# Moving the places of a search and a cached attention among the picks of an expert gather

## The chip, the cores and the metric

One core of one Trainium2 chip. The metric is the device time of one execution in microseconds (us); lower is better. PE is TensorE, DVE VectorE, ACT ScalarE, POOL GpSimd, SP SyncE.

## What is computed

One decoder layer, float32, for a prompt of 1024 tokens and 8 cached sequences of 8 new tokens. The part that matters here is the last: output projection and gated residual, a norm, and the PEER retrieval over 128 x 128 single-neuron experts.

```python
mix = jnp.concatenate([hA.reshape(B, T, W_A), att.reshape(B, T, W_B)], axis=-1).astype(x.dtype) @ w_out
x = x + gate1 * mix
h2 = rmsnorm(x, norm2_g) * (1 + scale2) + shift2
x = x + gate2 * peer(h2, peer_wq, peer_keys, peer_u, peer_v)
# inside peer, per block of tokens
qh = (xblk @ w_q).reshape(PEER_BLOCK, PEER_HEADS, 2, PEER_DQ // 2)
s = jnp.einsum('nhpd,pkd->nhpk', qh, sub_keys).astype(jnp.float32)
sv, si = lax.top_k(s, K)                                  # K = 16
cand = (sv[:, :, 0, :, None] + sv[:, :, 1, None, :]).reshape(PEER_BLOCK, PEER_HEADS, K * K)
cidx = (si[:, :, 0, :, None] * N_SUBKEYS + si[:, :, 1, None, :]).reshape(PEER_BLOCK, PEER_HEADS, K * K)
fv, fpos = lax.top_k(cand, K)
eidx = jnp.take_along_axis(cidx, fpos, axis=-1)
gate = jax.nn.softmax(fv, axis=-1)
act = jax.nn.gelu(jnp.einsum('nd,nhkd->nhk', xblk, u_tab[eidx]), approximate=False)
return jnp.einsum('nhk,nhkd->nd', (gate * act).astype(xblk.dtype), v_tab[eidx])
```

The new tokens of the cached sequences also attend to 2048 cached positions each; that attention is spread over the same loop.

## The kernel before

The program has four stages; the first three (conditioning, input projection with the matrix memory, prompt attention) take some 900 us and are not touched. Stage 3 is the rest.

Stage 3 runs ten turns, `tile(i, n)`: first the search for token tile 0 alone, then for i = 0 to 7 the picks of tile i together with the search for tile n = i+1, and at last the 64 packed picks of the cached sequences' tokens. All engines run the same loop over c = 0 to 127, each its own part of it. Order is fixed by the program: an engine does, at each c, first the work of pick c, then `search(n, c)`, then `sample(i, c)`, and waits where it stands.

- The pick: GpSimd issues an indirect gather of one expert row (2 x 1024 numbers) for each of 128 tokens into slot c % 6 of a ring (line 1314) once the sum of pick c-6 is done. VectorE multiplies the first half with h2 and adds up (line 1685, called the dot). ScalarE makes gelu(dot), times gate, and spreads it on a diagonal (lines 1505, 1506, 1509; four diagonals in turn). TensorE multiplies the diagonal with the slot's second half and accumulates (line 1424, the sum); this frees the slot.
- The search: transposes of the mixed rows (C_TURN), their copies on ScalarE (C_TURNED), the output product in 8 parts (C_OUT, line 1344), x1 on VectorE in two halves (C_X1, lines 1545 and 1548), Square, Ln and Exp for the norm on ScalarE (C_SQ, line 1451 on), h2 on VectorE (C_H2), transposes of h2 (C_TURN2). Then 16 rounds j, one per 4 positions: two halves of a query product on TensorE (line 1362), its copy on ScalarE (line 1459), the score on TensorE (line 1372), and on VectorE a copy (line 1566) and the 16 best of 128 (`best`, five instructions and their waits); after each odd round the 256 candidates of a head are merged and their 16 best taken in two parts. Then the places are turned into expert numbers (C_PLACE, 12 instructions over 128 x 1024 values on VectorE, one per position; the gate's Exp on ScalarE, line 1462) and handed over (C_EARLY for the first 64 picks, after the loop for the rest).
- The attention: 84 steps, one per 8 picks from c = 24 on, 12 per tile, in tiles i = 0 to 6. A step uses one 0.5 MB chunk of keys (K) or values (V). The S_ constants say how many positions after the step's place each engine takes its part; a pair of sequences has 21 steps, with one long Exp on ScalarE (line 1485) after its 10 key steps.
- SyncE's queue loads the next tile's rows (mix, x, gate1), after the transposes the norm's gain, after x1 the shift and stores x1 (line 1273), then the chunks.

The constants that give the places:

```python
C_TURN, C_TURNED, C_OUT, C_X1, C_SQ, C_H2, C_TURN2 = 1, 4, 7, 14, 20, 23, 27
C_Q, C_QCOPY, C_SCORE, C_BEST = 33, 37, 39, 43
C_PLACE = 107
C_EARLY = 122
```

Of the kernel before, what the change touches and what calls it, by code (L numbers as in the profile page):

```python
# [50 lines left out]
HEADS = 8  # L51
# [1082 lines left out]
C_TURN, C_TURNED, C_OUT, C_X1, C_SQ, C_H2, C_TURN2 = 1, 4, 7, 14, 20, 23, 27  # L1134
C_Q, C_QCOPY, C_SCORE, C_BEST = 33, 37, 39, 43
C_PLACE = 107
C_EARLY = 122
# [4 lines left out]
S_BIASED, S_TOP, S_EXP, S_COPY, S_VALUE, S_BLOCKS, S_SQUARE, S_NORM = 3, 4, 5, 1, 2, 6, 8, 11  # L1142
# [4 lines left out]
def stage3(nc, block, sig, mem, psum, const, ins, outs, scratch):  # L1147
# [172 lines left out]
    def _(pe):  # L1320
        ident = const["ident"]

        def search(n, c):
# [30 lines left out]
            j, phase = divmod(c - C_Q, 4)  # L1354
# [10 lines left out]
            j, phase = divmod(c - C_SCORE, 4)  # L1365
            if c >= C_SCORE and j < 2 * HEADS and phase == 0:
                pe.wait_ge(sig["q"], 2 * HEADS * n + j + 1)
                if j == 0:
                    pe.wait_ge(sig["keys_in"], 16)
                if j >= 2:  # L1370
                    pe.wait_ge(sig["found"], 2 * HEADS * n + j - 1)
                nc.tensor.matmul(psum[:, 3 + j % 2, 0:NKEY], q_t[:, j % 2], keys_t[:, j % 2], start=True, stop=True).then_inc(sig["s_ps"], 1)  # L1372

        def sample(i, c):

            step = step_at(i, c + 2)
# [9 lines left out]
            if not step or step[3] == "V":  # L1386
                step = step_at(i, c - S_VALUE)
                if not step or step[3] == "K":
                    return
# [49 lines left out]
    def _(act):  # L1439
# [3 lines left out]
        def search(n, c, chain):  # L1443
            for first, at in ((0, C_TURNED), (2, C_TURN2 + C_TURNED - C_TURN)):
                if c in (at, at + 1):
                    half = c - at
                    act.wait_ge(sig["turned_ps"], 4 * n + first + half + 1)
                    a.activation(turned[:, 4 * half:4 * half + 4], psum[:, (2, 5)[half]].rearrange("p (k t) -> p k t", k=4), ACT.Copy).then_inc(sig["turned"], 1)  # L1448
            if c == C_SQ:
                act.wait_ge(sig["x1"], n + 1)  # L1450
                chain.link(a.activation(h2_next, x1, ACT.Square, accum_out=ss))
                chain.link(a.activation(ln, ss, ACT.Ln, scale=1.0 / D, bias=eps))
                a.activation(rs, ln, ACT.Exp, scale=-0.5).then_inc(sig["rms2"], 1)
            j, phase = divmod(c - C_QCOPY, 4)
            if c >= C_QCOPY and j < 2 * HEADS and phase == 0:
                act.wait_ge(sig["q_ps"], 2 * HEADS * n + j + 1)
                if j >= 2:
                    act.wait_ge(sig["s_ps"], 2 * HEADS * n + j - 1)
                a.activation(q_t[:, j % 2], psum[:, 5, j % 4 * P:j % 4 * P + P], ACT.Copy).then_inc(sig["q"], 1)
            if c == C_PLACE + 2:  # L1460
                act.wait_ge(sig["gate_arg"], n + 1)
                a.activation(gate_next, gate_next, ACT.Exp).then_inc(sig["gate_exp"], 1)
# [10 lines left out]
        def sample(i, c):  # L1473

            step = step_at(i, c - S_COPY)
# [6 lines left out]
            step = step_at(i, c - S_EXP)  # L1482
# [3 lines left out]
            step = step_at(i, c - 4)  # L1486
# [3 lines left out]
            step = step_at(i, c - S_SQUARE)  # L1490
# [41 lines left out]
    def _(dve):  # L1532
        v = nc.vector

        def search(n, c, chain):
# [25 lines left out]
            j, phase = divmod(c - C_BEST, 4)  # L1561
            if c >= C_BEST and j < 2 * HEADS and phase == 0:
# [6 lines left out]
            if c >= C_BEST and j < 2 * HEADS and phase >= 2 and j % 2 == 1:  # L1569
# [68 lines left out]
        def sample(i, c):  # L1638

            step = step_at(i, c - S_BIASED)  # L1640
# [8 lines left out]
            step = step_at(i, c - S_TOP)  # L1649
# [7 lines left out]
            step = step_at(i, c - S_BLOCKS)  # L1657
# [11 lines left out]
            step = step_at(i, c - S_NORM)  # L1669
# [119 lines left out]
```

## Time and profile before

| | |
|---|---|
| median of 3 runs | 4099.87 us (4098.4 to 4103.59) |
| profiled execution, its own time | 4099.87 us |
| its span, first to last instruction | 4098.0 us |
| TensorE, VectorE, ScalarE, GpSimd busy | 3361.7, 2409.5, 1494.2, 1213.3 us |
| moved by DMA | 1392.18 MB, of it 1175.62 MB by the gathers' queue |

The rows further down use these forms. A line of the waits names the engine and line that waited, what released it, the total in us, the times, and the longest. A line of a timeline gives start and duration in us, engine, line, instruction, and in brackets the idle time before it with what ended it. A line by stretches gives the stretch and its length, then the busy time and number of instructions of TensorE, its weight loads, VectorE, ScalarE and GpSimd, the granted clock of TensorE as a share of full speed, the busy share of the DMA engines, and GB/s.

### The profile page before, as it was taken

What the parts mean: (1) busy time and instruction counts of PE and PEld (TensorE: products, weight loads), DVE (VectorE), ACT (ScalarE), POOL (GpSimd) and SP (SyncE); (2) the same over time, 40 slices, a digit from 0 to 9 for tenths busy, and PEclk for the clock granted to TensorE, in tenths of its full rate; (3) what the DMA queues carried; (4) which work ended last, traced back from release to release, by engine and by line L of the source; (5) the groups of instructions that cost most, each with busy time, mean ns of one, the idle gap of its engine ahead of it and who ended that gap; (6) DMA issues with size and microseconds to landing.
All of it is one profiled execution on the core that took longest, in us unless ns stands there. A gap on an engine that the chain in (4) does not pass through costs nothing. (4 is left out here: it accounts for less than half of the span.)

```text
span 4098.0 us, 38801 instructions
## 1 busy us (share of the span) xinstructions
PE 3361.7 (82%) x12560; PEld 1703.6 (42%) x12560; DVE 2409.5 (59%) x5583; ACT 1494.2 (36%) x4321; POOL 1213.3 (30%) x1157
## 2 busy tenths in 40 slices
PE   4999995774788789778878987896888789689877
PEld 2666663354344235334423433442343344235322
DVE  0455553446467557746764774676577457647844
ACT  0243343561333333433333333333333333333333
POOL 0000001100333343333334333343333334334433
PEclk8899997897999999989999999999999999899999
DMA  7244555622999999999999999999999999999998
GB/s 302 94 162 151 195 184 149 242 92 101 370 419 413 383 404 418 409 370 418 419 375 401 408 419 368 411 419 379 403 406 414 362 419 419 362 363 417 414 373 367
DMA packets 202644, 1392.18 MB, mean 340 GB/s; under 512 B 25526, under 2 KB 26358, under 8 KB 57410
## 3 DMA queue, kind: packets, MB, share of 16 engines
q0 software_dynamic: 164064, 1175.62, 70.9%
q1 hardware_dynamic: 36362, 197.92, 13.2%
q10 hardware_dynamic: 2016, 16.16, 1.0%
q8 instruction: 100, 1.64, 0.2%
q14 instruction: 102, 0.84, 0.1%
HBM read 1362.56 MB, written 98.33 MB: 356 GB/s over the span
## 5 line engine op out<-in xcount | busy, mean ns | idle before, releaser
L1424 PE MATMUL psum<-mem 128*128 128x512 f32 x4352 | 2149.5, 624 | 487.7 <-ACT mem L1509 483.5
L1685 DVE CUSTOM_DVE_ANT_0 mem<-mem 128x1024 f32<-128x1024 f32 x1088 | 1329.9, 1222 | 1063.1 <-DMA mem<-in_experts,mem 1051.4
L1314 POOL DMA_INDIRECT mem<-in_experts,mem x1088 | 1173.5, 1079 | 2130.2 <-PE psum L1424 1817.3
L1424 PEld LDWEIGHTS psum<-mem 128*128 128x128 f32 x4352 | 773.8, 194 | 1535.5 <-ACT mem L1509 800.3
L1505 ACT ACTIVATE mem<-mem 128x1 f32<-128x1 f32 x1088 | 220.4, 203 | 1809.8 <-DVE mem L1685 1808.9
L1509 ACT ACTIVATE mem<-mem 128x128 f32<-128x128 f32 x1088 | 436.6, 401 | 36.5
L1362 PEld LDWEIGHTS psum<-mem 128*128 128x128 f32 x2304 | 301.8, 193 | 128.9 <-issue 124.0
L541 PE MATMUL psum<-mem 128*128 128x512 f32 (+3 forms) x864 | 338.6, 542 | 2.1 <-DVE mem L664 1.2
L1506 ACT ACTIVATE mem<-mem 128x1 f32<-128x1 f32 x1088 | 320.5, 295 | 36.2
L1362 PE MATMUL psum<-mem 128*128 128x128 f32 x2304 | 305.1, 277 | 2.4 <-ACT mem L1448 0.7
L541 PEld LDWEIGHTS psum<-mem 128*128 128x128 f32 (+1 forms) x864 | 148.5, 189 | 163.0 <-issue 161.4
L443 POOL DMA_DIRECT2D qkv_rows<-mem x9 | 5.1, 563 | 567.3 <-DVE mem L787 518.6
L1614 DVE MAX8 mem<-mem 128x8 f32<-128x128 f32 (+1 forms) x432 | 146.4, 339 | 12.6
L572 PE MATMUL psum<-mem 128*128 128x128 f32 (+1 forms) x1152 | 148.7, 296 | 0.0
L572 PEld LDWEIGHTS psum<-mem 128*128 128x128 f32 x1152 | 145.8, 211 | 1.0 <-issue 0.2
L1615 DVE FIND_INDEX8 mem<-mem 128x8 uint32<-128x128 f32 (+1 forms) x432 | 143.1, 331 | 0.0
L1344 PE MATMUL psum<-mem 128*128 128x512 f32 x288 | 136.7, 601 | 7.0 <-DMA mem<-in_w_out 7.0
L1101 DVE CUSTOM_DVE_ANT_0 mem<-psum,mem 128x128 f32<-128x128 f32 (+7 forms) x64 | 48.5, 757 | 106.0 <-PE psum L959 79.5
L1685 DVE DVE_READ_ACCUMULATOR2_ANT mem<- 128x1 f32 x1088 | 89.9, 83 | 0.0
L1344 PEld LDWEIGHTS psum<-mem 128*128 128x128 f32 x288 | 55.7, 194 | 77.7 <-issue 77.7
L1372 PEld LDWEIGHTS psum<-mem 128*128 128x128 f32 x288 | 53.4, 190 | 73.1 <-issue 72.6
L258 PE MATMUL psum<-mem 128*32 128x512 f32 x192 | 36.4, 847 | 47.0 <-DMA mem<-in_w_ada 46.9
(265 smaller groups left out, 2135.4 us busy)
## 6 DMA issues: line engine op xcount, KB each, us to landing
out_k_s<-in_cache_k SPq DMA_DIRECT2D x8, 4080.0 KB, 16.9
out_v_s<-in_cache_v SPq DMA_DIRECT2D x8, 4080.0 KB, 29.7
mem<-in_keys_t SPq DMA_DIRECT2D x40, 512.0 KB, 8.4
mem<-in_vals SPq DMA_DIRECT2D x40, 512.0 KB, 8.1
mem<-mod_rows SPq DMA_DIRECT2D x34, 512.0 KB
mem<-in_experts,mem POOLq DMA_INDIRECT x1088, 10.7
mem<-in_w_ada POOLq DMA_DIRECT2D x16, 1024.0 KB, 5.2
mem<-in_w_in ACTq DMA_DIRECT2D x8, 1796.0 KB, 30.5
```

The lines of the kernel that those rows point to most:

```text
L541: mm = nc.tensor.matmul(psum[0:rows, bank, at:at + n], h_t[:, k, 0:rows], w_in[:, k, col:col + n], start=k == 0, stop=k == KD - 1)
L572: mm = nc.tensor.matmul(psum[:, c // 4, c % 4 * P:c % 4 * P + rows], w_in[:, k, O_QK + c * P:O_QK + (c + 1) * P], h_t[:, k, 0:rows], start ...
L1314: pool.indirect_dma_start(out=ring[:, s].rearrange("p a n -> p (a n)"), out_offset=None, in_=ins["experts"][:, :], in_offset=bass.Indirect ...
L1344: mm = nc.tensor.matmul(psum[:, 3 + half], turned[:, k], w_out[:, k, half * 512:(half + 1) * 512], start=k == 0, stop=k == KD - 1)
L1362: mm = nc.tensor.matmul(psum[:, 5, j % 4 * P:j % 4 * P + P], w_q[:, k, j * NKEY:(j + 1) * NKEY], turned[:, k], start=k == 0, stop=k == KD - 1)
L1424: mm = nc.tensor.matmul(psum[:, half], diag[:, c % 4], ring[:, c % N_SLOTS, 1, half * 512:(half + 1) * 512], start=c == 0, stop=c == picks ...
L1505: chain.link(a.activation(weight[:, c:c + 1], dots[:, c:c + 1], ACT.Gelu))
L1506: chain.link(a.activation(weight[:, c:c + 1], weight[:, c:c + 1], ACT.Copy, scale=gate[:, c:c + 1]))
L1509: a.activation(diag[:, c % 4], spread, ACT.Copy, scale=weight[:, c:c + 1]).then_inc(sig["diag"], 1)
L1614: chain.link(v.max(values[:, at:at + 8], src))
L1615: chain.step(v.max_index(places[:, at:at + 8], values[:, at:at + 8], src))
L1685: v.tensor_tensor_reduce(row, row, h2, 1.0, 0.0, ALU.mult, ALU.add, dots[:, c:c + 1]).then_inc(sig["dots"], 1)
```

## The change

Every stage of the search is given an earlier place, closer behind the one that feeds it. Round j of the query product stands at 30 + 4j (33 before). Its query copy, its score and its best-of are tied to C_Q: phase 2, phase 3, and phase 0 of the next round (C_QCOPY, C_SCORE and C_BEST are gone). The attention's parts move closer to their step in the same way: the key scores are taken over by VectorE 1 position after the step (3 before), the maximum at 2 (4), the Exp at 4 (5), the copy of transposed weights one position ahead of the step (1 after it), the value product at the step itself (2 after it), the blocks at 2 (6), the Square at 5 (8), the norm at 6 (11). No instruction is added or left out.

```diff
-C_TURN, C_TURNED, C_OUT, C_X1, C_SQ, C_H2, C_TURN2 = 1, 4, 7, 14, 20, 23, 27
-C_Q, C_QCOPY, C_SCORE, C_BEST = 33, 37, 39, 43
-C_PLACE = 107
-C_EARLY = 122
+C_TURN, C_TURNED, C_OUT, C_X1, C_SQ, C_H2, C_TURN2 = 1, 3, 6, 11, 18, 21, 26
+C_Q = 30
+C_PLACE = 98
+C_EARLY = 118
-S_BIASED, S_TOP, S_EXP, S_COPY, S_VALUE, S_BLOCKS, S_SQUARE, S_NORM = 3, 4, 5, 1, 2, 6, 8, 11
@@ TensorE, search
-            j, phase = divmod(c - C_SCORE, 4)
-            if c >= C_SCORE and j < 2 * HEADS and phase == 0:
+            if c >= C_Q and j < 2 * HEADS and phase == 3:
@@ TensorE, sample
             step = step_at(i, c)
-            if not step or step[3] == "V":
-                step = step_at(i, c - S_VALUE)
-                if not step or step[3] == "K":
-                    return
+            if not step:
+                return
@@ ScalarE, search
-            for first, at in ((0, C_TURNED), (2, C_TURN2 + C_TURNED - C_TURN)):
+            for first, at in ((0, C_TURNED), (2, C_TURN2 + 2)):
-            j, phase = divmod(c - C_QCOPY, 4)
-            if c >= C_QCOPY and j < 2 * HEADS and phase == 0:
+            j, phase = divmod(c - C_Q, 4)
+            if c >= C_Q and j < 2 * HEADS and phase == 2:
@@ ScalarE, sample
-            step = step_at(i, c - S_COPY)
+            step = step_at(i, c + 1)
-            step = step_at(i, c - S_EXP)
+            step = step_at(i, c - 4)
-            step = step_at(i, c - S_SQUARE)
+            step = step_at(i, c - 5)
@@ VectorE, search
-            j, phase = divmod(c - C_BEST, 4)
-            if c >= C_BEST and j < 2 * HEADS and phase == 0:
+            j, phase = divmod(c - C_Q - 4, 4)
+            if c >= C_Q + 4 and j < 2 * HEADS and phase == 0:
-            if c >= C_BEST and j < 2 * HEADS and phase >= 2 and j % 2 == 1:
+            if c >= C_Q + 4 and j < 2 * HEADS and phase >= 2 and j % 2 == 1:
@@ VectorE, sample
-            step = step_at(i, c - S_BIASED)
+            step = step_at(i, c - 1)
-            step = step_at(i, c - S_TOP)
+            step = step_at(i, c - 2)
-            step = step_at(i, c - S_BLOCKS)
+            step = step_at(i, c - 2)
-            step = step_at(i, c - S_NORM)
+            step = step_at(i, c - 6)
```

## Rows read from the trace of the kernel before

**Rows 1.** Waits of the whole execution (total us, times, longest).
```profile
POOL mem L1314 <- PE psum L1424: 1817.3, 984, 13.0
...
DVE mem L1685 <- DMA mem<-in_experts,mem: 1051.4, 747, 6.5
```

**Rows 2.** Busy time by stretches, tile i = 3.
```profile
2112.00:2141.00 29.00, 18.06 (x39) 8.21 (x40) 9.87 (x16) 8.16 (x26) 9.07 (x9) 0.71 0.97 377
...
2163.00:2180.00 17.00, 16.39 (x39) 6.95 (x37) 6.77 (x11) 8.54 (x22) 9.10 (x8) 1.00 0.84 304
...
2195.00:2375.00 180.00, 158.82 (x636) 83.59 (x636) 119.89 (x310) 67.74 (x226) 69.59 (x66) 0.99 1.01 412
2375.00:2470.00 95.00, 76.52 (x219) 30.01 (x219) 72.03 (x152) 35.55 (x113) 34.24 (x33) 0.98 0.96 396
```

**Rows 3.** Dots 34 to 98, tiles 0 and 7.
```profile
L1685 DVE CUSTOM_DVE_ANT_0 mem<-mem x65: 1204/1225/1227, 1134.7 to 1305.1; 128x1024 f32<-128x1024 f32 x65
...
L1685 DVE CUSTOM_DVE_ANT_0 mem<-mem x65: 1204/1225/1241, 3678.1 to 3839.8; 128x1024 f32<-128x1024 f32 x65
```

**Rows 4.** The gathers (line 1314), from issue to landing.
```profile
DMA to landing us min/median/max: 5.8/10.7/18.9
```

**Rows 5.** VectorE in order of time, search stretch, tile 3.
```profile
2303.02 1.22 DVE L1685 CUSTOM_DVE_ANT_0 mem<-mem 128x1024 f32<-128x1024 f32 x1
...
2305.20 1.22 DVE L1685 CUSTOM_DVE_ANT_0 mem<-mem 128x1024 f32<-128x1024 f32 x1
...
2306.36 0.29 DVE L1566 COPY mem<-psum 128x128 f32<-128x128 f32 x1
...
2308.41 1.20 DVE L1685 CUSTOM_DVE_ANT_0 mem<-mem 128x1024 f32<-128x1024 f32 x1
...
2316.47 1.23 DVE L1685 CUSTOM_DVE_ANT_0 mem<-mem 128x1024 f32<-128x1024 f32 x1 [1.22 <-DMA mem<-in_experts,mem]
```

**Rows 6.** TensorE, the same stretch (x8 is two sums).
```profile
2308.10 0.63 PE L1414 MATMUL psum<-mem 16*32 16x256 f32 x8
2308.66 1.98 PE L1424 MATMUL psum<-mem 128*128 128x512 f32 x4
2310.48 0.38 PE L1372 MATMUL psum<-mem 128*128 128x128 f32 x2
2310.70 3.75 PE L1424 MATMUL psum<-mem 128*128 128x512 f32 x8
2314.29 1.05 PE L1362 MATMUL psum<-mem 128*128 128x128 f32 x8
2315.18 1.88 PE L1424 MATMUL psum<-mem 128*128 128x512 f32 x4
...
2318.76 1.55 PE L1424 MATMUL psum<-mem 128*128 128x512 f32 x3 [0.80 <-ACT mem L1509]
```

**Rows 7.** End of the output product, second half of x1.
```profile
2167.21 1.88 PE L1344 MATMUL psum<-mem 128*128 128x512 f32 x4
2168.93 10.46 PE L1424 MATMUL psum<-mem 128*128 128x512 f32 x24
...
2169.13 0.69 DVE L1545 TENSOR_TENSOR mem<-psum,mem 128x512 f32<-128x512 f32 x1 [1.15 <-PE psum L1344]
```

**Rows 8.** The Square on ScalarE and the store of x1 in SyncE's queue.
```profile
2175.64 1.04 ACT L1451 ACTIVATE mem<-mem 128x1024 f32<-128x1024 f32 x1
...
2173.07 0.43 SPq L1273 DMA_DIRECT2D x_rows<-mem  x1
```

**Rows 9.** ScalarE's exponentials (ns, min/median/max).
```profile
L1485 ACT ACT_TABLE_LOAD  x4: 1283/1283/1283, 1316.1 to 3295.1; - x4
L1485 ACT ACTIVATE mem<-mem x4: 1374/1374/1375, 1317.4 to 3296.4; 128x1296 f32<-128x1296 f32 x4
...
L1462 ACT ACTIVATE mem<-mem x9: 311/311/313, 1012.4 to 3871.0; 128x128 f32<-128x128 f32 x9
```

**Rows 10.** TensorE at the turn into tile i = 3.
```profile
2114.43 3.75 PE L1424 MATMUL psum<-mem 128*128 128x512 f32 x4 [6.19 <-ACT mem L1509]
```

More of the change, by code:

```diff
@@ L1485, in sample @@
                 a.activation(s_probs, s_probs, ACT.Exp, bias=s_ntop, accum_out=s_den).then_inc(sig["s_exp"], 1)
-            step = step_at(i, c - 4)
             if step and step[2] == KT_ROWS + 4 and step[1] + 1 < PAIRS:
```

## The prediction

> **What bounds the kernel now.** Words first. In stage 3 a *tile* is one turn of the outer loop: 128 *picks* c = 0 to 127 for token tile i, while the search for tile n = i+1 is dealt out over the same positions c. For each pick GpSimd issues a 1.05 MB gather into one of six slots, VectorE makes a *dot*, ScalarE turns it into a diagonal, TensorE makes the *sum* (two products of 512 columns), which frees the slot. At position c each engine does its pick's work first, then what the search has at c, then the cached attention's step.
>
> I read the waits first. GpSimd waits for the sum to free a slot, VectorE for the gathered data [rows 1]: a ring that turns with the data. Then one whole tile by stretches [rows 2]. The DMA share is 0.97 to 1.02 at full rate everywhere but in two places: at the turn of the tile and in 17 us around picks 15 to 20 (0.84, 304 GB/s, so 0.16 x 17 = 2.7 us of empty DMA). In the 180 us in which the search makes queries and scores, the DMA is full (412 GB/s), VectorE is busy 0.67, TensorE 0.88. Third, how fast picks go there: 64 picks from dot 34 to dot 98 take 170.4 us with the attention's chunks (tile i=0), 21.3 us per 8 picks, and 161.7 us in tile i=7, which has none, 20.2 per 8 [rows 3]. Last, how much slack the ring has: a gather needs 5.8 us at least from issue to landing and 10.7 in the median [rows 4]. So about 4.9 us of each gather is queueing: a slot can be freed 4.9 us later before the DMA runs dry.
>
> **The change.** No instruction is added or removed; positions move. Three groups.
>
> *1. Queries, scores, best 16 (16 rounds per tile, one per 4 positions).* Before, round j has TensorE's query halves at 33+4j and 34+4j, ScalarE's copy at 37+4j, the score at 39+4j, VectorE's best-of at 43+4j. VectorE's best-of thus looks at a score made 4 positions earlier and never waits in the loop. After, the places are 30, 31, 32, 33 and 34 (+4j). The score sits at phase 3 and the best-of at the very next position. VectorE runs ahead of TensorE there: at position X it has its dot ready while the score of X-1 stands behind sum X-1. VectorE's queue holds dot X+1 behind that wait; ScalarE waits for this dot, TensorE for ScalarE. That closes a loop between the engines that now has to be gone through once in 4 picks:
>
> - score to the copy on VectorE: 0.38 us of the score [rows 6], and 0.04 from a product's end to the VectorE instruction that waited for it (2167.21 + 1.88 = 2169.09 to 2169.13) [rows 7]: 0.42
> - copy and best-of until the next dot starts, 2306.36 to 2308.41 [rows 5]: 2.05
> - dot to its sum, through ScalarE's three instructions, when TensorE is waiting, 2316.47 to 2318.76 [rows 5, 6]: 2.29
> - sum X+1 until the next item, as before a score, 2308.66 to 2310.48: 1.82; second query half until the next sum, 2314.29 to 2315.18: 0.89; sum X+2, half of 2310.70 to 2314.29: 1.80; sum X+3: 1.82 [rows 6]
>
> Sum 11.09 us per 4 picks, 22.2 per 8. With an attention step on TensorE once in 8 picks (0.56, 2308.10 to 2308.66 [rows 6]) 22.7. The DMA asks for 21.3, and 20.2 in tile 7. So the loop, not the DMA, sets the pace: 1.4 us more per 8 picks, 2.0 in tile 7. I looked for a second way round: the merging on VectorE (its second part puts 2.18 us between two dots, 2303.02 to 2305.20, its first, by the code, one instruction and a replacement more [rows 5]) and the copy of the query on ScalarE each end before TensorE needs their diagonal, by some 0.4 us, so neither lengthens the loop.
>
> From the first score at 33 to the last at 93 are 60 positions, 7.5 times 8: 10.8 us behind in tiles 0 to 6, 14.8 in tile 7. While the engines fall behind, gathers go on landing until the ring is used up; that data is there when the loop ends, and from position 98 on the engines catch up. The ring's slack of 4.9 us pays for that much; I take 4.3, as the sum behind the best-of now also frees its slot later than at an even pace. Left: 6.5 x 7 + 10.5 = 56 us. Lower bound: every sum at 1.72 us (the step from 2167.21 to the next sum at 2168.93 is such a back-to-back step [rows 7], three sums shorter by 0.1) and all 4.9 absorbed: 22.1 per 8, so 6.0 - 4.9 = 1.1 x 7 and (21.6 - 20.2) x 7.5 - 4.9 = 5.6, together 13 us. Upper bound: nothing absorbed, 10.8 x 7 + 14.8 = 90 us.
>
> *2. Table switches of ScalarE inside the tight stretch.* The gate's exponential costs a table load of 1.28, 0.31 and a load back, 2.9 us, once in a tile [rows 9]. Before, it stands at 109, where the ring's slack hides it; after, at 100, when the slack has just been used. Bounds 0 and 2.9 per tile; I take 1, as six picks pass between with some catching up: 8 us. The attention's exponential (1.28 + 1.37 + 1.28 = 3.9 us, 4 times in the kernel [rows 9]) moves from 5 to 4 behind its step and now falls between the query copy and the diagonal ahead of the next score; its blocks and maxima on VectorE move from 6 and 4 to 2, which is the position of a best-of, so they lie in the loop. Bounds 0 and 20 us for the kernel; I take 8.
>
> *3. Output product, x1, norm.* The output product starts at 6 instead of 7 and x1 is done at 16 instead of 19. TensorE goes through picks 2 to 20 without a pause, so the product ends 1.7 us earlier (one sum fewer ahead of it) and sums 7 to 13 end 1.7 later. VectorE's second x1 half waited 1.15 us for the product at 18 [rows 7]; at 15 it comes three picks of 2.5 us earlier and waits some 7 us. But TensorE then holds sums 14 and 15 still to do (3.4 us), and dot 16 comes back in time for the third, so I cost this at nothing; without those two sums it would cost 3.4. The Square (1.04 us), Ln and Exp with three table loads of 1.28, some 5.5 us [rows 8, 9], come 2 us earlier and delay sums 19 and 20 by some 4 us; as a gather has 4.9 us to spare in the median [rows 4], this is hidden too, if barely. What can be gained: the store of x1 and the load of shift2, 1 MB, issued at 2173.07 [rows 8] when the DMA is already half empty, go out some 3 us earlier and fill part of the 2.7 us hole. Bounds 0 and 2.7 per tile, less the later gathers 13 to 19 (up to 1.7 us): I take a gain of 0.5, 4 us in all.
>
> The handing over of indices at 118 instead of 122 gives nothing: the next tile's first gather also waits for slot 0, used last by pick 126. The search of tile 0, before any pick, keeps its order on VectorE, which bounds it.
>
> Sum: 56 + 8 + 8 - 4 = 68 us. The profiled execution took 4099.87 (span 4098.0), which is also the median of the runs: 4168 us.
>
> *The clock.* TensorE will wait some 0.7 us more in each round (11.3 us on average instead of 10.6). The granted clock is 0.99 in the search stretch at a busy share of 0.88, and still 0.98 in the 95 us behind it, at 0.81; it is 0.71 only at the turn, where TensorE had stood still for over 6 us [rows 2, 10]. After, the share would be 159/192 = 0.83, between the two, so I leave the clock as it is. The Trainium skill (TensorE: Matmul & The Clock Gate, Part 1) says that the array runs at half rate by default and that only activity releases it. By that rule, were the waits enough to bring the level down, every sum would cost what it costs at the turn; by the rows it would not, and the trace's 0.98 at 0.81 speaks against it here.
>
> **The rivals.**
> - *The ring absorbs nothing or catching up fails*, because the hot one-hot instructions from 100 to 111 leave VectorE hardly a gap: 90 + 8 to 23 + 8 to 20 us, 4215 or so. For it: there VectorE has an instruction over 1024 columns beside each dot. Against: 16 free picks follow.
> - *Hidden*: the loop is shorter than my sum, at most 21.3 + 4.9/7.5 = 22.0 us per 8, and the slack takes it all: 4100. It asks for 0.7 us less than the rows give.
> - *Faster*: hidden as well, and the earlier x1 store fills the whole hole around pick 18: 8 x 2.7 = 22 us less, 4078. It decides only below the same 22.0 us per 8. VectorE's waits would then be gone at 19 to 22 and not appear at 34 to 94.
> - *The clock falls* to its lower level in the search: a sum costs 3.75 us (2114.43, at the turn [rows 10]) and not 1.8, three in each of 16 rounds, 8 tiles: 3 x 1.95 x 16 x 8 = 750 us. Not likely for the reason above.
>
> **How the numbers follow.** Forecast 0.68; nothing absorbed 0.17; hidden 0.05; faster 0.06; clock 0.04. The forecast's own range is 4120 to 4200. The range that leaves out 2 in 10 runs from 4115, near the lower bounds, to 4220, into the first rival. A change of 0.2% (8 us) is about what a measurement of this kernel can tell from none: faster 0.06, same 0.04, slower 0.90.
>
> **What would show it.** Step 1: 22.7 us per 8 picks between dots 34 and 98 (20.2 to 22.2 in tile 7), at first with full DMA, later with a share near 0.93; VectorE's copy at line 1566's place waiting for the score about 15 times per tile, GpSimd's gathers landing after 6 to 7 us. Step 2: one stall of 2.9 us behind pick 100. Step 3: a wait of some 7 us before the second x1 product, no loss of picks there. I am wrong if those 8 picks take 21.3, if the loop is longer by an edge that I left out, or if the early part costs more than the hole gives back.

## The result and the profile after

The kernel became slower: 4197.45 us (median of 4 runs, 4194.14 to 4201.74) against 4099.18 us (4098.4 to 4103.59), 98 us more. All 14 runs on record of the kernel after have a median of 4192.0 us (4180.44 to 4201.74), 93 us more, and the ratio goes by all of them: 1.0226 with an interval of 1.0209 to 1.0243. Both medians lie inside the range of 4115 to 4220; they are 29 and 24 us above the 4168 that were forecast. The profiled execution took 4192.06 us (span 4190.2, where before had 4098.0), so the traces account for 92 us; all sums below are made of them.

No instruction was added, so the waits of the whole execution come first (engine and line that waited, what released it, total us, times, longest). Line 1313 is the gather now, 1680 the dot, 1561 VectorE's copy of the score, 1455 ScalarE's copy of the query, 1504 the diagonal, 1420 the sum.

```profile
POOL mem L1313 <- PE psum L1420: 1886.6, 999, 16.1
...
DVE mem L1680 <- DMA mem<-in_experts,mem: 758.3, 497, 6.4
...
DVE mem L1561 <- PE psum L1370: 304.1, 130, 8.2
ACT mem L1455 <- PE psum L1361: 278.2, 144, 4.5
```

Against [rows 1] VectorE waits for data 250 times less and 293 us less; a new wait of 304 us for the score stands in its place, 130 times, about 16 in each of 8 tiles. The data is early and the order of the instructions is late: the sign that a loop between engines, and no longer the DMA, sets the pace. GpSimd waits 69 us more for a free slot.

The pace itself, dots 34 to 98 of tiles 0 and 7, then dots 42 to 90 of tile 0 (ns, first and last start in us):

```profile
L1680 DVE CUSTOM_DVE_ANT_0 mem<-mem x65: 1204/1219/1232, 1128.8 to 1310.8; 128x1024 f32<-128x1024 f32 x65
...
L1680 DVE CUSTOM_DVE_ANT_0 mem<-mem x65: 1203/1218/1254, 3758.7 to 3932.3; 128x1024 f32<-128x1024 f32 x65
...
L1680 DVE CUSTOM_DVE_ANT_0 mem<-mem x49: 1204/1219/1226, 1151.8 to 1287.1; 128x1024 f32<-128x1024 f32 x49
```

Tile 0 takes 182.0 us where [rows 3] has 170.4, tile 7 173.6 where they have 161.7. Well inside the stretch of tile 0, 48 picks take 135.3 us, 22.55 per 8. In tile 7, where no step of the attention lies in the loop, the whole 64 give 21.7 per 8.

VectorE in order of time, one round of tile 3 (start, duration, and in brackets the idle time before it with what ended it):

```profile
2288.51 0.29 DVE L1561 COPY mem<-psum 128x128 f32<-128x128 f32 x1 [1.75 <-PE psum L1370]
...
2290.56 1.20 DVE L1680 CUSTOM_DVE_ANT_0 mem<-mem 128x1024 f32<-128x1024 f32 x1
...
2300.16 0.29 DVE L1561 COPY mem<-psum 128x128 f32<-128x128 f32 x1 [2.24 <-PE psum L1370]
```

TensorE in the same round:

```profile
2288.08 0.38 PE L1370 MATMUL psum<-mem 128*128 128x128 f32 x2
...
2292.82 1.98 PE L1420 MATMUL psum<-mem 128*128 128x512 f32 x4 [1.64 <-ACT mem L1504]
2294.64 1.05 PE L1361 MATMUL psum<-mem 128*128 128x128 f32 x8
2295.53 1.88 PE L1420 MATMUL psum<-mem 128*128 128x512 f32 x4
2297.35 0.64 PE L1408 MATMUL psum<-mem 128*32 128x256 f32 x8
2297.92 1.98 PE L1420 MATMUL psum<-mem 128*128 128x512 f32 x4
2299.74 0.38 PE L1370 MATMUL psum<-mem 128*128 128x128 f32 x2
```

Here the prediction's loop can be gone through: score at 2288.08, copy at 2288.51, dot behind the best-of at 2290.56, its sum at 2292.82, then query half, sum, attention step, sum, score at 2299.74. That is 11.66 us with an attention step (0.57 of it, 2297.35 to 2297.92); the prediction's 11.09 + 0.56 is 11.65. Only one round in two has the step, hence 22.55 per 8.

### The profile page after: what moved, and what is told of

Its sections match the earlier page's. It is cut to its first block and busy times, and to the rows that moved or that the text cites. A ratio compares the mean times of both kernels' runs of the same rounds, so it can differ in the third digit from the quotient of the medians.

```text
span 4190.2 us, 38799 instructions
## 1 busy us (share of the span) xinstructions
PE 3364.1 (80%) x12560; PEld 1712.2 (41%) x12560; DVE 2400.4 (57%) x5583; ACT 1490.2 (36%) x4319; POOL 1235.2 (29%) x1157
## 3 DMA queue, kind: packets, MB, share of 16 engines
q8 instruction: 100, 1.64, 0.2%
## 5 line engine op out<-in xcount | busy, mean ns | idle before, releaser
L1313 POOL DMA_INDIRECT mem<-in_experts,mem x1088 | 1195.5, 1099 | 2202.2 <-PE psum L1420 1886.6
L1680 DVE CUSTOM_DVE_ANT_0 mem<-mem 128x1024 f32<-128x1024 f32 x1088 | 1313.3, 1220 | 766.8 <-DMA mem<-in_experts,mem 758.3
L1420 PEld LDWEIGHTS psum<-mem 128*128 128x128 f32 x4352 | 784.5, 196 | 1600.1 <-ACT mem L1504 858.1
L1361 PEld LDWEIGHTS psum<-mem 128*128 128x128 f32 x2304 | 302.9, 194 | 125.6 <-issue 124.5
L1561 DVE COPY mem<-psum 128x128 f32<-128x128 f32 x144 | 41.9, 291 | 304.1 <-PE psum L1370 304.1
L572 PEld LDWEIGHTS psum<-mem 128*128 128x128 f32 x1152 | 145.9, 211 | 1.0 <-issue 0.2
L1455 ACT ACTIVATE mem<-psum 128x128 f32<-128x128 f32 x144 | 40.2, 279 | 278.2 <-PE psum L1361 278.2
L1343 PEld LDWEIGHTS psum<-mem 128*128 128x128 f32 x288 | 55.6, 194 | 77.1 <-issue 77.1
## 6 DMA issues: line engine op xcount, KB each, us to landing
out_v_s<-in_cache_v SPq DMA_DIRECT2D x8, 4080.0 KB, 29.7
```

The costliest lines, as they stand in the source:

```text
L572: mm = nc.tensor.matmul(psum[:, c // 4, c % 4 * P:c % 4 * P + rows], w_in[:, k, O_QK + c * P:O_QK + (c + 1) * P], h_t[:, k, 0:rows], start ...
L1313: pool.indirect_dma_start(out=ring[:, s].rearrange("p a n -> p (a n)"), out_offset=None, in_=ins["experts"][:, :], in_offset=bass.Indirect ...
L1343: mm = nc.tensor.matmul(psum[:, 3 + half], turned[:, k], w_out[:, k, half * 512:(half + 1) * 512], start=k == 0, stop=k == KD - 1)
L1361: mm = nc.tensor.matmul(psum[:, 5, j % 4 * P:j % 4 * P + P], w_q[:, k, j * NKEY:(j + 1) * NKEY], turned[:, k], start=k == 0, stop=k == KD - 1)
L1420: mm = nc.tensor.matmul(psum[:, half], diag[:, c % 4], ring[:, c % N_SLOTS, 1, half * 512:(half + 1) * 512], start=c == 0, stop=c == picks ...
L1680: v.tensor_tensor_reduce(row, row, h2, 1.0, 0.0, ALU.mult, ALU.add, dots[:, c:c + 1]).then_inc(sig["dots"], 1)
```

## The experiments

Ratios are of the times against the kernel before, with 95% intervals. "A stretch" is the difference between the starts of two dots, averaged over tiles 0 to 7: before, 170.3 us from dot 34 to 98, 76.0 from 98 to 127.

**The loop cut at one place.** The kernel after, with the best-of (and the merging that follows it) one position further from its score, and the turning into expert numbers one later because it comes behind them.

```diff
-C_PLACE = 98
+C_PLACE = 99
-            j, phase = divmod(c - C_Q - 4, 4)
-            if c >= C_Q + 4 and j < 2 * HEADS and phase == 0:
+            j, phase = divmod(c - C_Q - 5, 4)
+            if c >= C_Q + 5 and j < 2 * HEADS and phase == 0:
...
-            if c >= C_Q + 4 and j < 2 * HEADS and phase >= 2 and j % 2 == 1:
+            if c >= C_Q + 5 and j < 2 * HEADS and phase >= 2 and j % 2 == 1:
```

> The changed kernel with one edit: VectorE's best-of stands two positions behind its score instead of one (C_Q + 5; C_PLACE 99). Loop theory: going round VectorE, ScalarE and TensorE may now take 5 picks for one round, so that the wait of the best-of no longer holds up the dot that the next score hangs on; 8 picks between dots 34 and 98 fall from 22.5 us to the DMA's 21.3, and the time from about 4194 us to 4100 to 4115. Rival, that the loss is in the query copy waiting on ScalarE (278 us of waits there in the changed kernel) or in the earlier first 30 positions: nothing changes in these and the time stays above 4170.

Measured: 4099.0 us (10 runs), ratio 0.9995 (0.9986 to 1.0004). The whole loss is gone. Its waits:

```profile
DVE mem L1680 <- DMA mem<-in_experts,mem: 959.9, 670, 7.5
...
ACT mem L1455 <- PE psum L1361: 87.5, 85, 5.4
...
DVE mem L1561 <- PE psum L1370: 17.6, 8, 7.2
```

304.1 us for the score became 17.6 (8 times, once a tile), and dots 34 to 98 take 170.6 us. One position of distance for one consumer is worth 93 us (4192.0 to 4099.0). All other moves of the change, together, cost nothing that can be measured. The query copy still waits 85 times, 87.5 us in all, and that costs nothing that can be measured: here the wait was dear only where it stood in a closed loop.

**Rounds alone.** The kernel before with the same short distances from query to best-of, nothing else.

```diff
-C_Q, C_QCOPY, C_SCORE, C_BEST = 33, 37, 39, 43
+C_Q, C_QCOPY, C_SCORE, C_BEST = 33, 35, 36, 37
```

> The kernel before, in which only the rounds of the search are drawn together: C_QCOPY, C_SCORE, C_BEST = 35, 36, 37 instead of 37, 39, 43, with the first query at 33 as before, and everything ahead of it, behind it and in the attention untouched. Loop theory: nearly the whole loss comes with this one line, 22.5 us per 8 picks, 4175 to 4200 us. Rival, that the loss is spread over the three groups of the change: 4130 or less.

Measured: 4156.48 us, ratio 1.0133 (1.0117 to 1.0148). That is neither of the two that were expected: this one line brings some 55 of the 93 us. Dots 34 to 98 take 179.4 us on average, 174.9 in tile 7, and the wait for the score is back:

```profile
DVE mem L1566 <- PE psum L1372: 285.1, 130, 7.1
```

**Attention alone.** The kernel before with only the attention's parts moved (K steps taken over after 1 position, value product at the step, and so on).

```diff
-S_BIASED, S_TOP, S_EXP, S_COPY, S_VALUE, S_BLOCKS, S_SQUARE, S_NORM = 3, 4, 5, 1, 2, 6, 8, 11
+S_BIASED, S_TOP, S_EXP, S_COPY, S_VALUE, S_BLOCKS, S_SQUARE, S_NORM = 1, 2, 4, -1, 0, 2, 5, 6
```

> The kernel before with only the attention's places moved (1, 2, 4, -1, 0, 2, 5, 6 instead of 3, 4, 5, 1, 2, 6, 8, 11). Loop theory: without the tight rounds nothing waits for them that lies on the path, as the ring hides ScalarE's 3.9 us: 4095 to 4108 us. Rival: VectorE, waiting for the key scores at the very next position, holds up the dots 84 times by some tenths and ScalarE's Exp falls ahead of a score: 4110 to 4130.

Measured: 4104.07 us, ratio 1.0005 (0.9996 to 1.0015): nothing.

**Early part alone.** The kernel before with only the output product, x1, the norm and the transposes moved.

```diff
-C_TURN, C_TURNED, C_OUT, C_X1, C_SQ, C_H2, C_TURN2 = 1, 4, 7, 14, 20, 23, 27
+C_TURN, C_TURNED, C_OUT, C_X1, C_SQ, C_H2, C_TURN2 = 1, 3, 6, 11, 18, 21, 26
```

> The kernel before with only the first 30 positions moved (C_TURNED, C_OUT, C_X1, C_SQ, C_H2, C_TURN2 = 3, 6, 11, 18, 21, 26); the rounds stay at 33. The changed kernel's trace has picks 8 to 16 slower by 4.6 us a tile and 16 to 24 faster by 4.5. Forecast: it comes out even, 4090 to 4105 us. Rival: the wait of VectorE for the output product (7.8 us between dots 15 and 16) costs 1 to 2 us a tile for good: 4108 to 4120.

Measured: 4102.59 us, ratio 1.0003 (0.9994 to 1.0012): nothing. Picks 8 to 16 lose 6.0 us per tile, picks 16 to 24 gain 4.9, and picks 0 to 34 together come to 0.5 us more.

**Rounds and attention.** Both of these lines in the kernel before.

```diff
-C_Q, C_QCOPY, C_SCORE, C_BEST = 33, 37, 39, 43
-S_BIASED, S_TOP, S_EXP, S_COPY, S_VALUE, S_BLOCKS, S_SQUARE, S_NORM = 3, 4, 5, 1, 2, 6, 8, 11
+C_Q, C_QCOPY, C_SCORE, C_BEST = 33, 35, 36, 37
+S_BIASED, S_TOP, S_EXP, S_COPY, S_VALUE, S_BLOCKS, S_SQUARE, S_NORM = 1, 2, 4, -1, 0, 2, 5, 6
```

> The kernel with only the rounds drawn together (4156 us; its tile 0 shows 21.8 us per 8 picks while keys are used, later ones 22.7 with values) and the attention's places moved as well. Loop theory: with the rounds at 33 + 4j the attention's step at offset 0 comes behind a score, outside the loop, and the value product, moved from offset 2 to 0, leaves it too: 21.8 us per 8 throughout, a few us less than 4156, 4140 to 4156. Rival: the 40 us that are missing between 4156 and the changed kernel are the attention's closeness by itself: 4180 to 4200 us.

Measured: 4142.09 us, ratio 1.0099 (1.0082 to 1.0115). Dots 42 to 90 of tile 0:

```profile
L1685 DVE CUSTOM_DVE_ANT_0 mem<-mem x49: 1204/1220/1226, 1158.4 to 1290.3; 128x1024 f32<-128x1024 f32 x49
```

131.9 us, 22.0 per 8, against 22.55 in the kernel after. With the round at 33 + 4j the score falls on the attention's own position and stands ahead of its step, so the step lies in the part of the round in which TensorE is idle anyway. With 30 + 4j the step lies between best-of and next score, in the loop. In tile 7, which has no step, dots 42 to 90 take 21.8 us per 8 in both. The 0.55 us per 8 picks, if tiles 1 to 6 are taken to be like tile 0, make 0.55 x 7.5 x 7 = 29 of the 47 us between the two profiled executions. Dots 34 to 98 hold 40 of the 47 and the picks behind them 10; the 11 us between 29 and 40 were not taken apart. (In the kernel with the rounds alone the value product comes two positions behind its step and is in the loop, key steps are not: it lies between the two.)

**Is the ring's slack real?** The kernel before with ten chained copies on ScalarE into an unused place of memory, once per tile at pick 66, behind that pick's diagonal.

```diff
+            if c == 66:
+                for _ in range(10):
+                    chain.link(a.activation(junk, ident, ACT.Copy))
             if c == C_PLACE + 2:
```

> The kernel before with one addition: at position 66 of every tile ScalarE copies a 128x128 tile to an unused place ten times, each waited for, some 4.3 us. It measures what the ring pays of a single stall. By the prediction's slack (4.9 us between shortest and median landing) all of it: 4100 to 4108 us. Rival, that only the 2 to 3 us by which the landings shorten in the changed kernel's loop can be paid: 1.5 to 2.5 us a tile over 9 tiles, 4112 to 4125. Third: nothing is paid, 4.3 x 8, 4135.

Measured: 4101.01 us (before in the same runs 4100.99), ratio 0.9998 (0.9988 to 1.0008). The stall in ScalarE's timeline, tile 3:

```profile
2311.58 0.40 ACT L1513 ACTIVATE mem<-mem 128x128 f32<-128x128 f32 x1
2311.89 3.36 ACT L1463 ACTIVATE mem<-mem 128x128 f32<-128x128 f32 x10
2315.28 0.20 ACT L1509 ACTIVATE mem<-mem 128x1 f32<-128x1 f32 x1
```

The stall came out at 3.4 us, and in 8 tiles it cost nothing that can be measured. Not all of it reached the ring, as ScalarE had been idle for part of that time anyway. The dot that it held up, and TensorE's next sum:

```profile
2311.77 1.22 DVE L1689 CUSTOM_DVE_ANT_0 mem<-mem 128x1024 f32<-128x1024 f32 x1
...
2316.30 1.99 PE L1425 MATMUL psum<-mem 128*128 128x512 f32 x4 [0.83 <-ACT mem L1513]
```

The dot ended at 2312.99 and ScalarE took it up at 2315.28, 2.3 us late; TensorE waited 0.83 us for it, and 0.8 to 1.4 us in each of the 8 tiles. So a single delay of some 2.3 us, below the 4.9 us of [rows 4], is paid in full; a single one near 4.9 us was not tried.

**One slot less.** The kernel before with five slots.

```diff
-N_SLOTS = 6
+N_SLOTS = 5
```

> The kernel before with a ring of 5 slots instead of 6. It measures what the ring's slack is worth. If the 4.9 us between the shortest (5.8) and the median landing (10.7) were all queueing, as the prediction has it, one slot fewer takes 2.65 us of it and the picks between dots 34 and 98 stay at 21.3 us per 8; only the turns and picks 15 to 22 lose, 4110 to 4130 us. Rival: less than 2.65 us of it is slack that can be given away, because the slots come free at uneven times and the DMA runs dry at the worst of them: 22 us or more per 8 picks, 4160 us or more.

Measured: 4188.49 us, ratio 1.0222 (1.0204 to 1.0239). The time is the rival's; the pace, 21.8 us per 8, lies between the 21.3 that were expected and the rival's 22. Dots 34 to 98 take 174.6 us, only 4.3 more, 35 us of the 88. Most of the rest lies in picks 0 to 34 (111.5 us instead of 106.1, 43 us in all), 10 us behind pick 98. There the kernel's own counting may hurt: each tile starts again at slot 0, and with five slots the last picks 125, 126, 127 used 0, 1, 2. The landing of its gathers in the search stretch of tile 0:

```profile
DMA to landing us min/median/max: 7.8/8.4/10.0
```

For comparison the kernel after, same stretch, with six slots:

```profile
DMA to landing us min/median/max: 6.8/8.3/9.8
```

And the kernel before:

```profile
DMA to landing us min/median/max: 10.3/10.8/11.3
```

The medians of the first two are nearly the same, but with five slots dots 42 to 90 of tile 0 take 21.7 us per 8 and in the kernel after 22.55. What differs is how evenly the gathers go out. Between dots 34 and 98 of the 8 tiles, two gathers in a row start more than 4 us apart 9 times in the kernel before, 12 times with five slots, and 104 times in the kernel after (13 per tile). So the shorter queueing of the kernel after is a consequence of its loop and not its limit. The run says one thing more: with the queueing down to 8.4 us the pace is already 0.5 us per 8 worse than with six slots, and no loop is closed.

**Can it catch up?** The kernel after with the turning into expert numbers put back to where before has it, so that the first picks behind the loop are free of it.

```diff
-C_PLACE = 98
-C_EARLY = 118
+C_PLACE = 107
+C_EARLY = 122
```

> The changed kernel with C_PLACE back at 107 and C_EARLY at 122, so that 9 positions without search work stand between the last round and the one-hot instructions of VectorE. If the engines can't catch up because these follow at once, the tile now gets back the slack, 2 to 4 us: 4165 to 4180 us. Rival, that there is nothing to get back since the DMA itself ran dry in each round: 4190 to 4198 us.

Measured: 4193.68 us, ratio 1.0223 (1.0206 to 1.0240): nothing comes back, and dots 98 to 127 take 74.5 us as before this edit. VectorE's one-hot instructions are not what keeps the kernel from catching up; there is little to catch up with.

**The gate's Exp.** The kernel after with only this table switch moved, from pick 100 to 109.

```diff
-            if c == C_PLACE + 2:
+            if c == C_PLACE + 11:
```

> The changed kernel with ScalarE's exponential of the gate (with its two table loads, 2.9 us) at C_PLACE + 11 = 109, its place before the change, instead of 100. Step 2 of the prediction: it cost 1 us a tile at 100, so 8 us less than the changed kernel, 4183 to 4190 us. Rival, that the engines fail to catch up behind the loop because of it: 2 to 3 us a tile, 4165 to 4178. Third: nothing, 4190 to 4198.

Measured: 4189.56 us, ratio 1.0220 (1.0203 to 1.0237) beside 1.0226 (1.0209 to 1.0243). The difference of 0.0006, 2.5 us, is smaller than either interval: the 8 us that the prediction gave it are neither shown nor excluded.

**The other direction.** If distance is what counts, then the search can start later and keep its distances, as the kernel before is at its worst in the first picks of a tile. Kernel before, first stages later, the rounds moved to end at the same place; SyncE issues the attention's first chunk ahead of its wait for h2.

```diff
-C_TURN, C_TURNED, C_OUT, C_X1, C_SQ, C_H2, C_TURN2 = 1, 4, 7, 14, 20, 23, 27
-C_Q, C_QCOPY, C_SCORE, C_BEST = 33, 37, 39, 43
+C_TURN, C_TURNED, C_OUT, C_X1, C_SQ, C_H2, C_TURN2 = 6, 9, 12, 19, 25, 28, 32
+C_Q, C_QCOPY, C_SCORE, C_BEST = 38, 40, 41, 43
```

> A try for a version better than both. The kernel before with the first stages 5 positions later (6, 9, 12, 19, 25, 28, 32), so that TensorE no longer stands for the loaded mix rows at position 1 (some 8 us in each tile), paid for with tighter rounds that don't close the loop (C_Q, C_QCOPY, C_SCORE, C_BEST = 38, 40, 41, 43: the best-of two positions behind the score); the first attention step's chunk is issued ahead of the wait for h2. The stall's share in picks 0 to 8 and the hole at picks 18 to 22 shrink by 3 to 6 us a tile: 4050 to 4080 us. Rival, that the ring hid the stall at position 1 anyway: 4095 to 4105.

Measured: 4101.2 us, ratio 1.0005 (0.9994 to 1.0015): no gain, as the rival said, but no loss either, with the score only one position behind the query copy and the best-of two behind the score. Then the same with slots counted through the tiles (the core of the diff; sum and dot take their slot by the same count). In the kernel before each tile starts at slot 0 and 128 is 21 x 6 + 2. So its pick 0 waits for the sum of pick 126, not of pick 122, and the ring is two deep at the turn.

```diff
+                k = i * PICKS + c
-                s = c % N_SLOTS
+                s = k % N_SLOTS
-                before = c - N_SLOTS if c >= N_SLOTS else last_use[s] - PICKS
-                pool.wait_ge(sig["summed"], i * PICKS + PICKS + before + 1)
+                pool.wait_ge(sig["summed"], PICKS + max(0, k - N_SLOTS + 1))
```

> The same, and the ring's slots counted through from tile to tile ((128 i + c) % 6), so that the next tile's first gather waits for pick 122 and not for 126. Between dots 127 and 128 the kernel before loses 5.6 us against 2.5; if the turn's bubble comes from the slot alone, 5 to 8 us a tile less than start_later: 4000 to 4035 us. Rival, that VectorE's and ScalarE's work at the turn (h2, y, the sums' copies) holds the first dot anyway: 4040 to 4070.

Measured: 4055.37 us, ratio 0.9891 (0.9872 to 0.9910): 46 us less than start_later, fewer than the 66 that were expected at least. Last the same with the output product's 8 parts at every other position from 11 to 25 instead of at 8 in a row, and x1 to the rounds behind it.

```diff
-C_TURN, C_TURNED, C_OUT, C_X1, C_SQ, C_H2, C_TURN2 = 6, 9, 12, 19, 25, 28, 32
-C_Q, C_QCOPY, C_SCORE, C_BEST = 38, 40, 41, 43
-C_PLACE = 107
-C_EARLY = 122
+C_TURN, C_TURNED, C_OUT, C_X1, C_SQ, C_H2, C_TURN2 = 6, 8, 11, 19, 29, 32, 36
+C_Q, C_QCOPY, C_SCORE, C_BEST = 40, 42, 43, 45
+C_PLACE = 109
+C_EARLY = 123
-            if C_OUT <= c < C_OUT + 8:
-                half, k0 = (c - C_OUT) // 4, (c - C_OUT) % 4 * 2
+            if C_OUT <= c < C_OUT + 16 and (c - C_OUT) % 2 == 0:
+                half, k0 = (c - C_OUT) // 8, (c - C_OUT) % 8
```

> The same again, and the output product's 8 parts at every other position (11 to 25) and the rest placed behind it (x1 at 19 and 27, Square 29, h2 32, transposes 36, rounds from 40, C_PLACE 109, C_EARLY 123). TensorE then has 2.6 us of work per pick there and not 3.4, so it doesn't fall 8 us behind: the DMA's hole at picks 18 to 22 goes, 1 to 3 us a tile less than start_later_ring. Rival: no gain, as the hole is gone already.

Measured: 4016.06 us, ratio 0.9791 (0.9773 to 0.9810): 2.1% faster than before and 4.3% than after. The last step took off 39 us, 4.9 per tile, more than the 1 to 3 that were expected. Where it comes from, in us between the starts of dots, average of 8 tiles:

| picks | before | after | start_later | start_later_ring | spread_product |
|---|---|---|---|---|---|
| 0 to 8 | 29.5 | 29.8 | 27.3 | 22.0 | 21.9 |
| 8 to 16 | 20.8 | 25.4 | 22.3 | 23.6 | 23.2 |
| 16 to 24 | 26.1 | 21.6 | 21.7 | 21.3 | 19.9 |
| 24 to 34 | 29.7 | 29.7 | 34.4 | 34.6 | 29.2 |
| 34 to 98 | 170.3 | 183.6 | 170.7 | 171.0 | 173.1 |
| 98 to 127 | 76.0 | 74.5 | 76.0 | 75.5 | 75.6 |

The ring takes the first 8 picks from 27.3 to 22.0 (5.3 x 8 = 42 us). Picks 8 to 16 give 10 of them back, so that picks 0 to 34 win 34 of the 46 us; the step from dot 127 to the next tile's first, where the expectation looked for the gain, stays at 8.0 us against 8.3. In the last kernel picks 24 to 34, from which the transposes of h2 are gone (36 instead of 32; the last part of the output product stands at 25), go from 34.6 to 29.2; 2.1 of it come back behind pick 34, where these transposes stand. By stretches the 99 us around picks 0 to 34 of tile 3 are now filled (stretch, length, busy time and number of instructions of TensorE, weight loads, VectorE, ScalarE, GpSimd, granted clock, DMA share, GB/s); the turn and the hole of [rows 2] had 0.97 at 377 and 0.84 at 304 GB/s:

```profile
2080.00:2179.00 99.00, 83.28 (x193) 35.27 (x192) 48.94 (x79) 39.02 (x118) 40.97 (x35) 0.93 0.99 408
```

The ring counted through alone, with the stages where before has them, was not run.

## Why the forecast held in kind and missed in size

**Step 1, the loop: right, and its size nearly so.** 22.7 per 8 was predicted and 22.55 measured, 22.2 and 21.7 in tile 7. The cut at one place shows that this loop is the cause: with the best-of one position later the whole loss is gone. The even part is (22.5 - 21.3) x 8 x 7 + 11.9 = 79 us where the prediction had 90.

**The first mis-sized term: the ring's absorption.** The prediction let the ring pay 4.3 us per tile (34 us) and expected to see it as catching up behind position 98. Dots 98 to 127 take 74.5 us instead of 76.0: 1.5 us per tile, 12 in all. (It is 2.0 and 2.7 per tile in the kernels with the rounds alone and with rounds and attention.) Freeing the picks there brought nothing, so it is not a busy engine that prevents it. The trace shows where the slack went. GpSimd's gathers, tile 3:

```profile
2288.52 0.94 POOL L1313 DMA_INDIRECT mem<-in_experts,mem  x1 [0.78 <-PE psum L1420]
2290.46 0.94 POOL L1313 DMA_INDIRECT mem<-in_experts,mem  x1 [1.00 <-PE psum L1420]
2296.58 0.94 POOL L1313 DMA_INDIRECT mem<-in_experts,mem  x1 [5.19 <-issue]
2297.82 0.94 POOL L1313 DMA_INDIRECT mem<-in_experts,mem  x1 [0.30 <-issue]
```

What the DMA moved from 2288 to 2328, one number for each us:

```profile
GB/s 426 426 418 418 401 418 434 426 410 320 197 344 442 377 446 438 426 418 426 426 434 401 418 426 401 377 410 426 434 410 434 410 303 377 410 301 387 385 311 401
```

And of before, from 2240 to 2280, in the same stretch of the search:

```profile
GB/s 410 434 434 401 410 418 418 434 393 418 418 430 430 393 426 410 426 426 426 410 434 410 418 426 410 434 418 426 418 401 430 410 414 426 418 426 426 418 426 410
```

The loop frees slots in bursts. Two gathers go out, then none for 6.1 us (2290.46 to 2296.58), then two again. TensorE's wait for the dot behind the best-of, 1.64 us, lies in this gap; the sum that frees the slot ends at 2294.80, and what GpSimd waits for in the last 1.8 us the profile does not show. The next two rounds have gaps of 4.6 us (from 2302.11 and from 2313.00). Behind the first gap (2297 to 2299) and the third (2320 and 2323) the DMA falls below 350 GB/s, behind the second it does not, although a gather still needs 8.3 us in the median to land where 5.8 would do [rows 4]. So of the 4.9 us of slack only 10.8 - 8.3 = 2.5 are used up in the median, and the DMA moves less all the same. The prediction took the median queueing for a store of time that can be used to the last; it is one against a single delay (2.3 us cost nothing), and not against one that comes every round with the slots in bursts. That the bursts are the reason is read from these rows and from the counts of the gaps; no run took the bursts away and left the loop.

The prediction also looked for a DMA share near 0.93 later in the stretch. Dots 34 to 98 of tiles 3 and 7:

```profile
2252.66:2441.44 188.78, 159.12 (x633) 85.23 (x630) 128.55 (x358) 65.18 (x218) 71.38 (x65) 0.96 0.97 379
...
3758.72:3932.32 173.60, 144.84 (x528) 79.86 (x528) 126.12 (x344) 59.49 (x207) 68.75 (x64) 1.00 0.99 389
```

Before had 412 and 418 GB/s at a share of 1.01 there. The GB/s fall by 7 to 8% and the share by 2 to 4 points. And gathers landed after 8.3 us, not after 6 to 7: neither of the two signs that it named came as it said. (Of before, the prediction says 0.97 to 1.02 everywhere but at two places; [rows 2] have 0.96 from 2375 on.)

**The second: the attention's events in the loop, and what its ends cost.** All 7 tiles with attention exceed 8 x 22.5 = 180 us by 35 us together, where before exceeds its 170.4 by 8. That leaves 27 us for two things: the ends of the loop, for which the prediction had no term, and the events of the attention (a pair of sequences ends, or has its long Exp), for which it had 8 us, with bounds of 0 and 20. Taken by eights, the 27 us fall mostly to the events:

- Dots 34 to 42 take 22.5 us on average of the 7 tiles (21.5 to 22.7 in tiles 1 to 5, 23.0 in tile 0, 24.7 in tile 6). Beginning the loop costs nothing as a rule. In tile 6 a long Exp stands 12 us ahead of dot 34.
- Dots 42 to 90 take 22.55 per 8 in tiles 0 and 6, 22.6 in tile 1, and 23.2 to 24.0 in tiles 2 to 5, each of which has an event there. The 7 tiles together are 26 us above 22.5 per 8.
- Dots 90 to 98 take 28.2 us in tile 1, where a pair ends, and 23.1 on average in the other six: 0.6 x 6 = 4 us for leaving the loop. Tile 0 has 23.8 there, but 21.9 in the kernel with the later gate's Exp, which up to that place is the same.

So some 4 us are the ends and some 23 the events. No run separated them, and executions differ by some us in one tile (tile 3 takes 188.8, 187.4 and 184.4 us in the three kernels that are the same up to dot 98), so this split is an estimate. The gate's Exp lies behind position 98; its 8 us are in the 12 of the catching up and could not be told apart. TensorE where a pair ends, tile 3:

```profile
2345.05 1.88 PE L1420 MATMUL psum<-mem 128*128 128x512 f32 x4
2346.77 1.05 PE L1361 MATMUL psum<-mem 128*128 128x128 f32 x8
2350.88 3.78 PE L1420 MATMUL psum<-mem 128*128 128x512 f32 x4 [3.06 <-ACT mem L1504]
2354.45 1.91 PE L1361 MATMUL psum<-mem 128*128 128x128 f32 x8
...
2363.22 3.48 PE L1420 MATMUL psum<-mem 128*128 128x512 f32 x4 [2.95 <-ACT mem L1504]
```

VectorE has the blocks of the pair between the best-of and the dot there:

```profile
2347.36 0.40 DVE L1658 TENSOR_TENSOR mem<-psum,mem 128x256 f32<-128x256 f32 x1
2347.80 0.59 DVE L1662 TENSOR_REDUCE mem<-mem 128x64 f32<-128x256 f32 x1
2348.43 0.25 DVE L1663 TENSOR_SCALAR mem<-mem 128x64 f32<-128x64 f32 x1
2348.60 1.22 DVE L1680 CUSTOM_DVE_ANT_0 mem<-mem 128x1024 f32<-128x1024 f32 x1
...
2360.31 0.29 DVE L1561 COPY mem<-psum 128x128 f32<-128x128 f32 x1 [7.04 <-PE psum L1370]
```

They take 1.2 us (2347.36 to 2348.60), TensorE's wait is 3.06 us instead of 1.64, and behind it a sum takes 3.78 us and a query half 1.91 where they took 1.9 and 1.05. That is the lower of the clock's two levels, 1.2 GHz. The stretches say the same: granted clock 0.83 and 0.91 with the DMA at 0.91 and 0.83, where the 20 us from 2300 have 1.00 and 1.01.

```profile
2300.00:2320.00 20.00, 16.61 (x69) 9.21 (x71) 15.28 (x42) 6.72 (x24) 7.26 (x7) 1.00 1.01 419
...
2340.00:2360.00 20.00, 16.94 (x60) 9.07 (x58) 10.75 (x28) 7.30 (x22) 6.42 (x6) 0.83 0.91 354
2360.00:2380.00 20.00, 15.57 (x67) 8.40 (x66) 14.58 (x43) 8.35 (x25) 6.92 (x6) 0.91 0.83 298
```

By the rule of the Trainium skill that the prediction weighed (TensorE: Matmul & The Clock Gate, Part 1), the array is slow by default and only activity keeps it fast; the trace agrees, at single places. The prediction was right that the rounds' own waits of 1.6 us do not bring the clock down (1.00 in those 20 us), and overlooked that an event on top of them does. So the clock's rival, with its 750 us, was wrong as a whole, and at this place the array spent some 10 us at the lower level ((0.17 + 0.09) x 2 x 20 us). Moving the attention alone costs nothing (ratio 1.0005). In that kernel, and in the one with the best-of one position later, which has the same attention places beside the opened loop, the granted clock is 1.00 from 2220 to 2480, all through the picks of tile 3 behind dot 34. So these events were dear only together with the closed loop.

**Step 3, the early part: right that it costs next to nothing, the gain not seen.** The second x1 product waits for the output product, and picks 8 to 16 lose 36.5 us over the tiles and 16 to 24 win 35.8:

```profile
2199.52 0.69 DVE L1540 TENSOR_TENSOR mem<-psum,mem 128x512 f32<-128x512 f32 x1 [4.40 <-PE psum L1343]
```

The wait is 4.4 us and not 7, [rows 7] had 1.15. Picks 0 to 34 come to +2.8 us. Tile 0's first dot starts 4.7 us earlier (1031.1 instead of 1035.8), but 3.6 of these lie ahead of stage 3, which no move touches: its first transpose starts at 901.6 instead of 905.2. In the kernel with the best-of one position later, with the same early part, it starts at 910.6, so this is scatter between executions. The search of tile 0 itself takes 129.5 us instead of 130.6. That makes +1.7 us for the early part where -4 was predicted, and the early part alone measured no difference.

Sum of the traces: 79 for the loop's even part, 27 for events and ends, -12 for the catching up, 2.8 - 1.1 for the early part, and -3.6 of scatter: 92 us, all that the spans differ by. Without the scatter it is 96, where the prediction's sum was 90 - 34 + 8 + 8 - 4 = 68. The 28 us between them are +14 for absorption and gate's Exp taken together (-34 + 8 predicted, -12 measured), +15 for the events and +4 for the ends, +6 for the early part, and -11 for the loop's even part. That the time fell well inside the range owes something to luck: the loop was over-sized by 11 us while absorption and events were mis-sized by 29 the other way. Of the rivals, nothing absorbed (4215) is as near to the measured 4192 as the forecast is, and in mechanism not far off, with 1.5 us absorbed per tile; but the one-hot instructions that it named did not matter.

## What to carry to other kernels

In kernels whose engines run in a fixed order beside each other, follow each value that passes from engine to engine and back: product, copy, score, best-of, next dot, next product. Where a consumer stands one position behind its producer, that way closes into a loop whose length must be below the pace of what bounds the kernel, and one position more can be worth all of it (some 93 us here). Do not count queueing behind a DMA as a store against delays that come in every round: here it paid for a single one of 2.3 us per tile, but only 1.5 of some 13 us per tile that came bit by bit. And look for the rare events that fall inside such a loop; outside it they were hidden.

## What the hardware showed unexpectedly

- A stall of 3.4 us of ScalarE, which held up a dot by 2.3 us, cost nothing in 8 tiles (ratio 0.9998), while a loop that is 1.2 us per 8 picks longer than the DMA's pace was paid almost in full.
- The median from issue to landing says little on whether the DMA is full: in tile 0, 8.4 us with five slots go with 21.7 us per 8 picks, 8.3 us in the kernel after with 22.55.
- Nor does the DMA's busy share: in tile 7 it fell from 1.01 to 0.99 while the rate fell from 418 to 389 GB/s.
- The granted clock held 1.00 with waits of 1.6 us in every round, and was at its lower level behind one of 3.06 us.
